# A hybrid decoder layer on eight cores: fewer idle products in the last expert steps, tables made on the chip, one turned block written earlier

## The chip, the cores and the metric

The kernel runs on the 8 cores of one Trainium2 chip, with no exchange between them. The time is device time of the slowest core, in microseconds (us). TensorE is called PE here, VectorE DVE, ScalarE ACT, GpSimd POOL, SyncE SP.

## The reference

One layer for 512 tokens of width 1024, in float32. It ends in a lookup of single-neuron experts: for each token and each of 8 heads, 16 of 16384 experts are chosen and their rows of `emb_u` and `emb_v` used.

```python
h = rmsnorm(x, g_mix[i])
proj = h @ w_in[i]                      # retention q, k, v, gate; window q, k, v
ro = silu(rg) * head_layernorm(retention_chunkwise(rotary(rq), rotary(rk), rv))
so = sliding_window_sink_attention(rmsnorm(sq), rmsnorm(sk), sv, sinks[i])
x = x + concat(ro, so) @ w_out[i]
h = rmsnorm(x, g_ffn[i])
# peer_ffn: q = h @ w_query; scores against 2 x 128 sub keys; the 16 best of each half,
# the 16 best of their sums, softmax gate; then
#   a = h . emb_u[expert];  y = sum_k gelu(a_k) * gate_k * emb_v[expert_k]
x = x + peer_ffn(h, ...)
gate = sigmoid(rmsnorm(x, g_ple[i]) @ w_ple_gate[i])
x = x + gate * (p[i] @ w_ple_proj[i])
# in retention_chunkwise, for head h with gamma = 1 - 2 ** (-5 - h):
# dec[i, j] = gamma ** (i - j) where i >= j, else 0;  w_k[j] = gamma ** (C - 1 - j);  w_q[i] = gamma ** (i + 1)
```

## The kernel before

Each core owns 64 tokens and computes keys and values for the 512 tokens that end with its own (the window `xT_win`). The program has two stages with a barrier between them.

**The mixer** (`mixer`, from L310). SP issues every load: the window, then the weights in units of 1 MB (`Weights.load`, L160) in the fixed order of L427 to L452, with three lists of small constants between them: `consts` (L400: cosines, sines, gains, key weights `wk`, identity), `score_consts` (L402: mask, sinks, `decay`, `wq`) and `late` (L304: `fold`, own x, sub keys, embeddings). PE works through a list written by hand (L549 to L638): key products, window products, retention queries and gate, then the value products (`U_V`, unit 9, and the one after) with the window scores, the turned keys and queries, the retention scores (L592) and the states between them. ACT copies each unit of `U_V` into its high half (L197, `split_hi`) as soon as it has landed, and DVE (L203) makes the low half. DVE rotates keys and queries (L782), finishes the softmax of the window, weighs the turned queries (`rqwT`, L860) and multiplies the retention scores with the decay table (L864). Transposes go through `ident`. At the end x1, the residual of both batches of 32 tokens, is there.

**The experts** (`experts`, from L905). The 64 tokens are two batches of 32, laid out over 128 partitions as 4 groups of heads, so that 2 batches x 2 rounds of heads x 16 experts make 64 steps. `route` (L1213) turns a round's scores into 16 indices: the first alone (L1228), the next seven (L1248), then the other eight (L1205). POOL gathers each step's rows, 128 rows of 8 KB (u and v, 1 MB), in order of steps into 13 buffers (L991), once the buffer's last step is done (`y_done`); the steps 62 and 63 come as u and v halves (L998). The gather of step 9 also waits for the last of the query products (`panel_full`), since its buffer held their weights. In step j, DVE multiplies u with h and sums (`dot`, L1287), ACT takes the gelu (L1169), DVE makes a diagonal of gelu x gate (`weigh`, L1295) and PE multiplies it with v, four products (L1100), each of which the profile records twice. The four query products of 32 tokens (L264, `batch_product`) run ahead of the steps; those of batch 1 wait for the turned x1 of batch 1, which `keep_turned_batch` (L277) writes at the end of `route(0)` (L1273).

The tail: behind each of the steps 56 to 61 (`AWAKE_AT`, L910) PE gets three products of zeros (`keep_awake`, L1062, recorded on L1066), whose result nobody reads; behind step 60 also the embedding's products (L1036). After step 63 come the last residual (L1304), its transpose (L1043), the gate products (L264), the mean squares (L1058), the sigmoid (L1141) and the last two instructions (L1326, L1328).

## Time and profile before

| | us |
|---|---|
| three runs | 322.45, 322.67, 323.51; median 322.67 |
| the profiled execution, its own time | 323.83 |
| its span on the slowest core, core 2 | 322.0 |
| spans of the other cores | 318.5 to 321.0 |
| PE busy | 210.1 (65%) |
| DVE busy | 189.2 (59%) |
| ACT, POOL busy | 78.6, 84.2 |
| granted PE clock, mean over the cores | 0.738 to 0.770 |
| moved by DMA | 100.45 MB, mean 312 GB/s |

The span runs from a core's first instruction to its last. PE's busy time is split over two stages, dense in the mixer and thin in the experts, so its mean says little of either. The windows give the same numbers for one stretch, the timeline the instructions in order of time, with the idle time before each in brackets and what ended it. PEclk 1.00 is the higher of PE's two clock levels, 2.4 GHz, and 0.50 the lower, 1.2 GHz.

### The profile page before, as it was taken

What the parts mean: (1) busy time and instruction counts of PE and PEld (TensorE: products, weight loads), DVE (VectorE), ACT (ScalarE), POOL (GpSimd) and SP (SyncE); (2) the same over time, 40 slices, a digit from 0 to 9 for tenths busy, and PEclk for the clock granted to TensorE, in tenths of its full rate; (3) what the DMA queues carried; (4) which work ended last, traced back from release to release, by engine and by line L of the source; (5) the groups of instructions that cost most, each with busy time, mean ns of one, the idle gap of its engine ahead of it and who ended that gap; (6) DMA issues with size and microseconds to landing.
All of it is one profiled execution on the core that took longest, in us unless ns stands there. A gap on an engine that the chain in (4) does not pass through costs nothing.

```text
span 322.0 us, 4774 instructions; the slowest of 8 cores (318.5 to 322.0 us)
## 1 busy us (share of the span) xinstructions
PE 210.1 (65%) x1846; PEld 110.5 (34%) x1846; DVE 189.2 (59%) x524; ACT 78.6 (24%) x174; POOL 84.2 (26%) x77
## 2 busy tenths in 40 slices
PE   8999998999997582156406644066744333439995
PEld 3688875788544250011100411012300000003334
DVE  2475894610215909888888577868285546545532
ACT  3474318542113021211121211212510000000033
POOL 0000040500001707068305542033256434300000
PEclk9999999999999998555555765555865555557999
DMA  6999999999998999999999999999999999999910
GB/s 127 317 326 303 317 343 337 334 342 338 336 338 301 332 302 336 343 340 339 347 338 336 342 340 346 311 337 347 328 308 350 312 339 337 337 347 336 324 49 18
DMA packets 16583, 100.45 MB, mean 312 GB/s; under 512 B 2480, under 2 KB 3760, under 8 KB 5040
## 3 DMA queue, kind: packets, MB, share of 16 engines
q0 software_dynamic: 9504, 67.11, 61.8%
q1 hardware_dynamic: 7056, 33.03, 31.3%
q8 instruction: 15, 0.25, 0.3%
q14 instruction: 8, 0.07, 0.1%
HBM read 99.87 MB, written 0.26 MB: 311 GB/s over the span
## 4 chain that ended last, share of the span: by engine, by line
DMA 29%; DVE 20%; PE 14%; issue 4%; ACT 2%; DVEq 0%; POOLq 0%
DMA rows<-uv,idx 21%; DMA w_raw<-uv,idx 8%; PE bank L1066 6%; DVE w_raw L1287 3%; PE bank L1100 3%; PE bank L264 3%; DVE rows L1287 2%; DVE few_hit L1244 2%; ACT gelu L1169 1%; DVE diag L1295 1%; DVE top_i L1223 1%; DVE top_i L1258 1%; DVE rest L1251 1%; DVE top_s L1255 1%; DVE pos L1267 1%
## 5 line engine op out<-in xcount | busy, mean ns | idle before, releaser
L1100 PE MATMUL bank<-w_raw,diag 128*32 128x256 f32 x352 | 42.3, 571 | 79.3 <-DVE diag L1295 79.3
L991 POOL DMA_INDIRECT w_raw<-uv,idx x42 | 47.2, 1124 | 80.5 <-PE bank L1100 60.0
L1287 DVE SCALAR_TENSOR_TENSOR w_raw<-w_raw,h 128x1024 f32<-128x1024 f32 x44 | 53.8, 1223 | 16.8 <-DMA w_raw<-uv,idx 16.4
L1100 PEld LDWEIGHTS bank<-w_raw,diag 128*32 128x32 f32 x352 | 8.5, 131 | 109.9 <-DVE diag L1295 107.1
L1169 ACT ACTIVATE gelu<-dots 128x1 f32<-128x1 f32 x64 | 13.0, 203 | 125.4 <-DVE w_raw L1287 83.3
L1295 DVE TENSOR_SCALAR diag<-fold,gelu,gate 128x32 f32<-128x32 f32 x64 | 24.6, 385 | 26.1 <-ACT gelu L1169 26.0
L1100 PE MATMUL bank<-rows,diag 128*32 128x256 f32 x160 | 19.8, 585 | 17.8 <-DVE diag L1295 17.8
L1287 DVE SCALAR_TENSOR_TENSOR rows<-rows,h 128x1024 f32<-128x1024 f32 x20 | 24.4, 1220 | 10.2 <-DMA rows<-uv,idx 10.2
L991 POOL DMA_INDIRECT rows<-uv,idx x20 | 22.4, 1122 | 19.6 <-PE bank L1100 17.2
L1066 PE MATMUL bank<-few_hit 128*128 128x512 f32 x36 | 18.4, 652 | 0.0
L478 PE MATMUL bank<-w_hi,hT 128*128 128x512 f32 x64 | 17.9, 391 | 0.4 <-ACT w_hi L183 0.4
L216 PE MATMUL bank<-w_hi,hT 128*128 128x512 f32 (+1 forms) x48 | 17.1, 370 | 1.1 <-ACT w_hi L197 1.1
L217 PE MATMUL bank<-w_hi,hT 128*128 128x512 f32 (+1 forms) x48 | 16.5, 356 | 0.0
L264 PE MATMUL bank<-w_raw,ownT 128*32 128x256 f32 x160 | 13.0, 382 | 5.1 <-DVE ownT L277 3.5
L1100 PEld LDWEIGHTS bank<-rows,diag 128*32 128x32 f32 x160 | 3.9, 134 | 33.6 <-DVE diag L1295 31.4
L478 PEld LDWEIGHTS bank<-w_hi,hT 128*128 128x128 f32 x64 | 11.9, 188 | 3.6 <-issue 1.2
L220 PE MATMUL bank<-w_lo,hT 128*128 128x512 f32 (+1 forms) x48 | 11.0, 357 | 0.2 <-DVE w_lo L203 0.2
L235 PE MATMUL bank<-w_raw,ownT 128*64 128x256 f32 x96 | 10.8, 381 | 0.0
L478 PE MATMUL bank<-w_lo,hT 128*128 128x512 f32 x32 | 10.5, 390 | 0.0
L216 PEld LDWEIGHTS bank<-w_hi,hT 128*128 128x128 f32 x48 | 9.1, 189 | 3.3 <-ACT w_hi L197 1.4
L771 DVE SCALAR_TENSOR_TENSOR hT<-space,gcol,hT 128x512 fp32r<-128x512 f32 x8 | 5.6, 748 | 7.8 <-ACT hT L644 7.8
L1066 PEld LDWEIGHTS bank<-few_hit 128*128 128x128 f32 x36 | 6.9, 206 | 9.4 <-issue 9.4
(206 smaller groups left out, 322.7 us busy)
## 6 DMA issues: line engine op xcount, KB each, us to landing
w_raw<-wts SPq DMA_DIRECT2D x19, 1024.0 KB, 21.0
over_tokens<-wts SPq DMA_DIRECT2D x4, 1024.0 KB, 18.5
over_hi<-wts SPq DMA_DIRECT2D x2, 1024.0 KB, 17.4
space<-xT_win SPq DMA_DIRECT2D x2, 512.0 KB, 7.3
w_raw<-wts SPq DMA_DIRECT2D x2, 512.0 KB, 9.8
space<-xT_win SPq DMA_DIRECT2D x1, 1024.0 KB, 14.0
kq<-wts SPq DMA_DIRECT2D x1, 1024.0 KB, 12.3
over_lo<-wts SPq DMA_DIRECT2D x1, 1024.0 KB, 22.8
```

The source lines that it names most:

```text
L216: pe.matmul(out, ah, bh, start=(start and n == 0), stop=False)
L217: pe.matmul(out, al, bh, start=False, stop=False)
L220: last = pe.matmul(out, ah, bl, start=False, stop=(stop and n == many - 1))
L235: last = pe.matmul(out[half(n), 0:HB], a[:, h * HC + c, :], w.place[u0 + h][:, c * BANK + n * HB:c * BANK + (n + 1) * HB], start=(h + c == ...
L264: last = pe.matmul(out[quarter(q), 0:cols.stop - cols.start], aT[:, k, :], unit(q // 2, k // HC)[:, at + cols.start:at + cols.stop], start ...
L478: last = pe.matmul(kv_bank(b)[:, :], x[:, k, tokens(b)], high[k // HC][:, at], start=(k == 0 and x is hT_hi and high is w.hi), stop=(k == ...
L991: pool.indirect_dma_start(rows[j % ROWS], None, uv, bass.IndirectOffsetOnAxis(idx[:, j:j + 1], 0))\
L1066: pe.matmul(IDLE[:, :], zeros[:, 0:P], zeros, start=True, stop=True)
L1100: last = pe.matmul(Y[b][quarter(q), 0:QW], diag[j % 4][:, :], rows[j % ROWS][:, at:at + QW], start=first, stop=last_step)
L1169: act.activation(gelu[:, j:j + 1], dots[:, j:j + 1], ACT.Gelu).then_inc(gelu_done, 1)
L1287: dve.scalar_tensor_tensor(out=u, in0=u, scalar=1.0, in1=h2[j // BATCH_STEPS][:, :], op0=ALU.mult, op1=ALU.mult, accum_out=dots[:, j:j + 1 ...
L1295: dve.tensor_scalar(diag[j % 4][:, :], fold[:, 0:BT], gelu[:, j:j + 1], gate[:, j:j + 1], ALU.mult, ALU.mult).then_inc(diag_done, 1)
```

## The change

Five edits:

1. The idle products behind steps 56 to 61 become 3, 3, 2, 2, 1 and 2 instead of 3 each: 13 in all instead of 18.
2. Identity, fold and decay table are no longer loaded. POOL writes a grid of column minus partition plus 128 (`grid`, an iota), and DVE makes from it `ident` (where it is 128), `causal` (where it is at least 64) and `fold` (where it is 0 modulo 32) in `make_tables`, at its start.
3. The decay is put into the operands. The last key block is multiplied in place by `wk` on DVE, the turned queries for the scores become `rqwT` divided by its last column (`wq_inv`, a reciprocal), and the scores are multiplied with `causal` alone.
4. PE waits for the new results: `ident_made`, `rk_weighted` before the keys are turned, `rqw_done` at 2 before the retention scores, `fold_made`. The old wait for `rqw_done` at 1 goes.
5. In `route(0)` the turned x1 of batch 1 is written behind the first eight indices, no longer behind the last eight.

The host no longer makes `ident_c`, `fold_c` and `decay_c`. The diff, cut to the kernel's core:

```diff
@@ -301,13 +301,13 @@
         first = (b.gcol[:, :, :], g_cols)
-        late = [(b.fold[:, :], fold_c), (b.own[:, :, :], x_own), (b.keys[:, :, :], keys_t),
+        late = [(b.own[:, :, :], x_own), (b.keys[:, :, :], keys_t),
                 (b.pT[:, :, :], p_t)]
-        mixer(nc, sem, psum, w, b, xT_win, first, qk_gain, sinks, cos_c, sin_c, decay_c, wq_c, wk_c, mask_c, ident_c, late)
+        mixer(nc, sem, psum, w, b, xT_win, first, qk_gain, sinks, cos_c, sin_c, wq_c, wk_c, mask_c, late)
         experts(nc, sem, psum, w, b, uv, out)
...
 
-def mixer(nc, sem, psum, w, shared, xT_win, first, qk_gain, sinks, cos_c, sin_c, decay_c, wq_c, wk_c, mask_c, ident_c, late):
+def mixer(nc, sem, psum, w, shared, xT_win, first, qk_gain, sinks, cos_c, sin_c, wq_c, wk_c, mask_c, late):
 
@@ -364,7 +364,9 @@
         cos, sin = sb("cos", [P, NB, HALF]), sb("sin", [P, NB, HALF])
-        decay, wq, wk = sb("decay", [P, RH, OWN]), sb("wq", [P, HH, OWN]), sb("wk", [P, TB - 1, RH])
+        wq, wk, wq_inv = sb("wq", [P, HH, OWN]), sb("wk", [P, TB - 1, RH]), sb("wq_inv", [P, HH])
+        grid, grid_f, fold_bits = sb("grid", [P, P], I32), sb("grid_f", [P, P]), sb("fold_bits", [P, P], U32)
+        causal = sb("causal", [P, OWN])
         rkT, rqT, rqwT = later(HH, P), later(HH, OWN), later(HH, OWN)
@@ -378,6 +380,7 @@
         ones_set, zeros_set, state_zeroed = sem("ones_set"), sem("zeros_set"), sem("state_zeroed")
+        grid_set, ident_made, fold_made, rk_weighted = (sem(n) for n in ("grid_set", "ident_made", "fold_made", "rk_weighted"))
         inv_done, qk_inv_done, qk_root_done, ret_inv_done, ret_root_done = (
@@ -397,9 +400,8 @@
             sem(n) for n in ("x1_done", "x1T_full", "x1T_done", "sq2_done", "ms2_full", "inv2_done"))
-        consts = [(cos[:, :, :], cos_c), (sin[:, :, :], sin_c), (gqk[:, 0:2], qk_gain), (wk[:, :, :], wk_c),
-                  (ident[:, :], ident_c)]
-        score_consts = [(mask[:, :], mask_c), (sink[:, :], sinks), (decay[:, :, :], decay_c), (wq[:, :, :], wq_c)]
+        consts = [(cos[:, :, :], cos_c), (sin[:, :, :], sin_c), (gqk[:, 0:2], qk_gain), (wk[:, :, :], wk_c)]
+        score_consts = [(mask[:, :], mask_c), (sink[:, :], sinks), (wq[:, :, :], wq_c)]
         ALL_CONSTS, ALL_SCORE_CONSTS, ALL_LATE = 16 * len(consts), 16 * len(score_consts), 16 * len(late)
@@ -496,7 +498,7 @@
             def turn_window():
-                pe.wait_ge(const_landed, ALL_CONSTS)
+                pe.wait_ge(ident_made, 1)
                 pe.wait_ge(qk_ready, 1)
@@ -575,6 +577,7 @@
                         pe.wait_ge(rotated, NB)
+                        pe.wait_ge(rk_weighted, 1)
                         for p in range(HH):
@@ -586,7 +589,7 @@
                         pe.wait_ge(rkT_kept, 1)
-                        pe.wait_ge(rqT_kept, 1)
+                        pe.wait_ge(rqw_done, 2)
                         for p in range(HH):
@@ -608,7 +611,6 @@
             pe.wait_ge(state_kept, 2)
-            pe.wait_ge(rqw_done, 1)
             for i in range(2):
@@ -633,6 +635,7 @@
             pe.wait_ge(sq2_done, BATCHES)
+            pe.wait_ge(fold_made, 1)
             pe.wait_ge(late_landed, ALL_LATE)
@@ -754,6 +757,7 @@
 
+            pool.iota(grid[:, :], pattern=[[1, P]], base=P, channel_multiplier=-1).then_inc(grid_set, 1)
             pool.memset(ones[:, :], 1.0).then_inc(ones_set, 1)
@@ -788,7 +792,21 @@
 
+            def make_tables():
+
+                dve.wait_ge(grid_set, 1)
+                chain.step(dve.tensor_copy(grid_f[:, :], grid[:, :]))
+                chain.step(dve.tensor_scalar(fold_bits[:, :], grid[:, :].bitcast(U32), BT - 1, None, ALU.bitwise_and))
+                chain.settle()
+                dve.tensor_scalar(ident[:, :], grid_f[:, :], float(P), None, ALU.is_equal).then_inc(ident_made, 1)
+                chain.step(dve.tensor_scalar(causal[:, :], grid_f[:, 0:OWN], float(OWN), None, ALU.is_ge))
+                chain.settle()
+                chain.step(dve.tensor_copy(grid_f[:, :], fold_bits[:, :]))
+                chain.settle()
+                dve.tensor_scalar(fold[:, :], grid_f[:, :], 0.0, None, ALU.is_equal).then_inc(fold_made, 1)
+
             dve.memset(masked[:, 0:2, :], 0.0).then_inc(zeros_set, 1)
+            make_tables()
             dve.wait_ge(first_landed, 16)
@@ -830,7 +848,9 @@
             w.split_lo(dve, U_V)
-
+            dve.tensor_tensor(kq[:, TB - 1, :].rearrange("p (h d) -> p h d", d=HD),
+                              kq[:, TB - 1, :].rearrange("p (h d) -> p h d", d=HD),
+                              wk[:, TB - 2, :].unsqueeze(2).broadcast_to([P, RH, HD]), ALU.mult).then_inc(rk_weighted, 1)
 
@@ -856,13 +876,18 @@
                               rden.unsqueeze(2).broadcast_to([P, HH, HD]), ALU.mult).then_inc(mixS_done, 1)
+            chain.step(dve.reciprocal(wq_inv[:, :], wq[:, :, OWN - 1]))
+            chain.settle()
             dve.wait_ge(rqT_kept, 1)
             dve.tensor_tensor(rqwT[:, :, :], rqT[:, :, :], wq[:, :, :], ALU.mult).then_inc(rqw_done, 1)
+            dve.wait_ge(rqw_done, 1)
+            dve.tensor_tensor(rqT[:, :, :], rqwT[:, :, :], wq_inv[:, :].unsqueeze(2).broadcast_to([P, HH, OWN]), ALU.mult)\
+               .then_inc(rqw_done, 1)
             for odd in range(2):
...
                 at = slice(odd * HH, (odd + 1) * HH)
-                dve.tensor_tensor(attn[:, at, :].rearrange("p h i -> p (h i)"), psum[6 + odd][:, 0:2 * P],
-                                  decay[:, at, :].rearrange("p h i -> p (h i)"), ALU.mult).then_inc(attn_done, 1)
+                dve.tensor_tensor(attn[:, at, :], psum[6 + odd][:, 0:2 * P].rearrange("p (h i) -> p h i", h=HH),
+                                  causal[:, :].unsqueeze(1).broadcast_to([P, HH, OWN]), ALU.mult).then_inc(attn_done, 1)
 
@@ -907,8 +932,7 @@
     EMBED_AT = (BATCH_STEPS - 2, STEPS - 4)
-    AWAKE_AT = range(STEPS - 8, STEPS - 2)
-    AWAKE = 3
+    AWAKE = {STEPS - 8: 3, STEPS - 7: 3, STEPS - 6: 2, STEPS - 5: 2, STEPS - 4: 1, STEPS - 3: 2}
     LAST = 2
@@ -1059,10 +1083,10 @@
 
-            def keep_awake():
+            def keep_awake(products):
 
                 pe.wait_ge(zeros_set, 1)
-                for n in range(AWAKE):
+                for n in range(products):
                     pe.matmul(IDLE[:, :], zeros[:, 0:P], zeros, start=True, stop=True)
@@ -1102,8 +1126,8 @@
                     embedding(EMBED_AT.index(j))
-                if j in AWAKE_AT:
-                    keep_awake()
+                if j in AWAKE:
+                    keep_awake(AWAKE[j])
             turn_residual(1)
@@ -1246,7 +1270,9 @@
                 dve.tensor_copy(idx[:, r * TOPK + 1:r * TOPK + HALF_PICKS], few_sel[:, 1:HALF_PICKS]).then_inc(idx_done, 1)
-
+                if r == 0:
+                    dve.wait_ge(x1T_full, 1)
+                    keep_turned_batch(dve, ownT[:, :, batch(1)], X1T, gcol[:, 1, :]).then_inc(x1T_done, 1)
                 for p in range(2):
@@ -1268,9 +1294,6 @@
                 dve.tensor_scalar(negb[:, :], best[:, 0:1], -1.0, None, ALU.mult).then_inc(negb_done, 1)
-                if r == 0:
-                    dve.wait_ge(x1T_full, 1)
-                    keep_turned_batch(dve, ownT[:, :, batch(1)], X1T, gcol[:, 1, :]).then_inc(x1T_done, 1)
                 dve.wait_ge(exp_done, r + 1)
```

Three places of the order of instructions, as the program has them before and with the change.

PE, the expert steps 58 to 63 (L1100 and L1124 are a step's four products, L1066 and L1090 the idle ones, L1036 and L1060 the embedding's), before:

```order
L1100 MATMUL bank3<-rows2,diag2 32x256 x4
L1066 MATMUL bank7<-few_hit 128x512 x3
L1100 MATMUL bank3<-rows3,diag3 32x256 x4
L1066 MATMUL bank7<-few_hit 128x512 x3
L1100 MATMUL bank3<-w_raw6,diag0 32x256 x4
L1036 MATMUL bank0<-kq,pT 32x256 x8
L1066 MATMUL bank7<-few_hit 128x512 x3
L1100 MATMUL bank3<-w_raw7,diag1 32x256 x4
L1066 MATMUL bank7<-few_hit 128x512 x3
L1100 MATMUL bank3<-w_raw8,diag2 32x256 x4
L1100 MATMUL bank3<-w_raw0,diag3 32x256 x4
```

and with the change:

```order
L1124 MATMUL bank3<-rows2,diag2 32x256 x4
L1090 MATMUL bank7<-few_hit 128x512 x2
L1124 MATMUL bank3<-rows3,diag3 32x256 x4
L1090 MATMUL bank7<-few_hit 128x512 x2
L1124 MATMUL bank3<-w_raw6,diag0 32x256 x4
L1060 MATMUL bank0<-kq,pT 32x256 x8
L1090 MATMUL bank7<-few_hit 128x512
L1124 MATMUL bank3<-w_raw7,diag1 32x256 x4
L1090 MATMUL bank7<-few_hit 128x512 x2
L1124 MATMUL bank3<-w_raw8,diag2 32x256 x4
L1124 MATMUL bank3<-w_raw0,diag3 32x256 x4
```

Behind steps 58, 59, 60 and 61 (buffers `rows2`, `rows3`, `w_raw6`, `w_raw7`) the counts fall from 3 to 2, 2, 1 and 2; nothing else moves.

DVE, `route(0)`, where the turned x1 (L277, `ownT`) stood before, behind the last eight indices:

```order
L1199 TENSOR_TENSOR hit<-hit,top_f 128x256
L1202 TENSOR_REDUCE sel<-hit 128x16
L1205 SCALAR_TENSOR_TENSOR idx<-sel 128x8
L1270 TENSOR_SCALAR negb<-best 128x1
L277 TENSOR_TENSOR ownT<-bank,gcol 128x2x4x32
L1275 RECIPROCAL inv<-total 128x1
L1277 TENSOR_SCALAR gate<-expd,inv 128x16
L1287 SCALAR_TENSOR_TENSOR w_raw,dots<-w_raw,h_0 128x1024
```

and where it stands with the change, behind the seven indices of the first half:

```order
L1268 SCALAR_TENSOR_TENSOR few_hit,few_sel<-iota,few_pos,few_idx 128x64 x7
L1272 CAST idx<-few_sel 128x7
L277 TENSOR_TENSOR ownT<-bank,gcol 128x2x4x32
L1277 MATCH_REPLACE rest<-top_s,bank 128x128 x2
L1281 MAX top_s<-rest 128x8 x2
L1284 MAX_INDEX top_i<-top_s,rest 128x8 x2
L1234 TENSOR_TENSOR cand<-top_s 128x256
```

One instruction has moved ahead of the whole second half of the routing.

SP, the loads of the mixer around unit 9 (the second `w_raw0` load, the first value unit), before:

```order
L436 DMA wk<-wk_c 128x24
L436 DMA ident<-ident_c 128x128
L173 DMA w_raw5<-wts 128x2048
L173 DMA w_raw6<-wts 128x2048
L440 DMA mask<-mask_c 128x256
L440 DMA sink<-sinks 128x4
L440 DMA decay<-decay_c 128x512
L440 DMA wq<-wq_c 128x256
L173 DMA w_raw7<-wts 128x2048
L173 DMA w_raw8<-wts 128x2048
L173 DMA w_raw0<-wts 128x2048
```

and with the change:

```order
L438 DMA wk<-wk_c 128x24
L173 DMA w_raw5<-wts 128x2048
L173 DMA w_raw6<-wts 128x2048
L442 DMA mask<-mask_c 128x256
L442 DMA sink<-sinks 128x4
L442 DMA wq<-wq_c 128x256
L173 DMA w_raw7<-wts 128x2048
L173 DMA w_raw8<-wts 128x2048
L173 DMA w_raw0<-wts 128x2048
```

Identity and decay no longer stand ahead of the value unit. The fold, 64 KB, is gone from behind it.

## Rows read from the trace of the kernel before

**Rows 1.** The page: its first line
```profile
span 322.0 us, 4774 instructions; the slowest of 8 cores (318.5 to 322.0 us)
```

**Rows 2.** Windows of core 2: length, busy of each engine, PEclk, DMA share, GB/s
```profile
102.00:106.00 4.00, 3.25 (x54) 1.73 (x54) 3.68 (x28) 2.55 (x3) 2.06 (x2) 1.00 0.70 242
...
106.00:300.00 194.00, 92.47 (x808) 30.80 (x801) 130.15 (x384) 30.59 (x90) 72.86 (x64) 0.60 0.99 335
...
305.00:308.00 3.00, 3.00 (x27) 1.42 (x18) 2.88 (x6) 0.79 (x3) 0.00 (x0) 1.00 0.57 234
```

**Rows 3.** Timeline of core 2, the tail: start, us, engine, line, operation, idle before
```profile
290.40 4.23 PE L1066 MATMUL bank<-few_hit 128*128 128x512 f32 x6
...
294.56 0.64 PE L1100 MATMUL bank<-rows,diag 128*32 128x256 f32 x8
...
295.13 2.84 PE L1066 MATMUL bank<-few_hit 128*128 128x512 f32 x6
...
304.36 0.30 DVE L1295 TENSOR_SCALAR diag<-fold,gelu,gate 128x32 f32<-128x32 f32 x1 [0.27 <-ACT gelu L1169]
...
305.04 1.05 PE L1036 MATMUL bank<-kq,pT 128*32 128x256 f32 x16
...
307.28 0.65 DVE L1295 TENSOR_SCALAR diag<-fold,gelu,gate 128x32 f32<-128x32 f32 x2
...
312.13 1.07 PE L1100 MATMUL bank<-w_raw,diag 128*32 128x256 f32 x16
```

**Rows 4.** Spans of the cores: the second longest
```profile
core 7: 321.0 us, clock 0.742
```

**Rows 5.** Timeline of core 6 (two rows), then core 7: last diagonals, last products
```profile
304.78 0.65 DVE L1295 TENSOR_SCALAR diag<-fold,gelu,gate 128x32 f32<-128x32 f32 x2
...
308.58 1.07 PE L1100 MATMUL bank<-w_raw,diag 128*32 128x256 f32 x16
...
305.78 0.65 DVE L1295 TENSOR_SCALAR diag<-fold,gelu,gate 128x32 f32<-128x32 f32 x2
...
311.09 1.07 PE L1100 MATMUL bank<-w_raw,diag 128*32 128x256 f32 x16
```

**Rows 6.** Waits of PE, core 2, 0 to 122 us: in total, times, longest
```profile
PE bank L216 <- ACT w_hi L197: 1.1, 1, 1.1
```

**Rows 7.** DMA issues: size, median us to landing
```profile
decay<-decay_c SPq DMA_DIRECT2D x1, 256.0 KB, 11.6
...
fold<-fold_c SPq DMA_DIRECT2D x1, 64.0 KB, 19.6
```

**Rows 8.** Timeline of POOL, core 2: gathers of steps 1 and 9
```profile
104.86 0.94 POOL L991 DMA_INDIRECT w_raw<-uv,idx  x1 [1.69 <-DVE idx L1248]
...
120.99 0.94 POOL L991 DMA_INDIRECT w_raw<-uv,idx  x1 [7.54 <-PE bank L264]
```

**Rows 9.** Timeline of PE, core 2: query product of the second batch starts
```profile
110.86 1.50 PE L264 MATMUL bank<-w_raw,ownT 128*32 128x256 f32 x24 [3.49 <-DVE ownT L277]
```

**Rows 10.** Timeline, core 2: DVE at the start, POOL's first product
```profile
5.78 1.41 DVE L771 SCALAR_TENSOR_TENSOR hT<-space,gcol,hT 128x512 fp32r<-128x512 f32 x2 [4.38 <-ACT hT L644]
...
10.51 1.29 DVE L189 TENSOR_TENSOR w_lo<-w_raw,w_hi 128x512 fp32r<-128x512 f32 x2 [3.31 <-ACT w_hi L183]
...
39.98 1.59 POOL L753 TENSOR_TENSOR space<-kq,wk 128x512 f32<-128x512 f32 x1 [5.68 <-DVEq L789]
```

**Rows 11.** Timeline of DVE, core 2, in the mixer
```profile
57.02 1.29 DVE L838 TENSOR_TENSOR masked<-bank,mask 128x512 f32<-128x512 f32 x2 [2.79 <-PE bank L510]
...
78.10 0.76 DVE L864 TENSOR_TENSOR space<-bank,decay 128x256 f32<-128x256 f32 x2 [8.43 <-PE bank L592]
```

**Rows 12.** Windows of core 2, then its timeline: gate products of batch 0
```profile
107.00:111.00 4.00, 0.51 (x8) 0.14 (x8) 3.59 (x15) 0.40 (x2) 2.85 (x4) 1.00 0.98 342
...
126.00:127.00 1.00, 0.00 (x0) 0.00 (x0) 0.96 (x11) 0.00 (x0) 0.90 (x1) 0.50 1.11 377
...
224.72 3.64 PE L264 MATMUL bank<-over_tokens,ownT 128*32 128x256 f32 x32
```

## The prediction

> **What bounds the kernel now.** I read the page first: core 2 sets the span, 322.0 us [rows 1]. The profiled execution took 323.83 us, 1.8 us more than this span, and lies 1.16 us above the median of the three runs, 322.67. Then the windows [rows 2]. From 106 to 300 us the DMA engines are 99% busy at 335 GB/s: the gathers of the expert rows are the bound of the middle, and neither PE nor DVE is. Between 102 and 106 us the share is 0.70, so 1.2 us of DMA time go unused: the weights have run out and the gathers are only starting. From 305 to 308 us the share is 0.57; the last rows are in by about 307.6 us, and the span runs 14 us longer.
>
> What holds those 14 us is in the timeline of the tail [rows 3]. From step 56 on PE is never idle. Step 57's four products start at 294.56 us, three idle products at 295.13, step 58 at 297.90 (295.13 + 2.77), so a step costs 3.34 us, of which an idle product is 2.77 / 3 = 0.92 us and the step's own work 0.57. The last rows' diagonals are ready at 307.58 and 307.93 us, yet PE starts step 62 at 312.13. It is 4.5 us behind its inputs, and it is behind them by its own idle products. So in the last six steps the bound has passed from the DMA to PE.
>
> **Edit 1: idle products 18 to 13.** Nothing but the counts changes: 3, 3, 2, 2, 1, 2. All five removed ones lie behind step 57, where the clock is already up, so they are 5 x 0.92 = 4.6 us if PE stays the bound. Step by step on core 2: step 58 stays at 297.90; step 59 starts at 297.90 + 0.57 + 1.85 = 300.32; step 60 at 302.74; the embedding's products (312.13 - 294.56 - 5 x 3.34 = 0.87 us of PE's time) and one idle product bring step 61 to 302.74 + 0.57 + 0.87 + 0.92 = 305.10, behind its diagonal at 304.66; step 62 comes to 307.52 and finds its diagonal 0.06 us short. Step 62 and 63 thus move from 312.13 to about 307.63: 4.5 us. I take 4.3, as the second halves of the last two rows may land up to 308 us [rows 2]. On core 7 [rows 4] both last diagonals are there at 306.43 and the pair of steps would start at 311.09 - 4.62 = 306.47: the full 4.6. On core 6 the same sum gives 303.96 with diagonals at 305.11 and 305.43, so it gains 3.6, but it is not the slowest [rows 5]. Ends: 3.6 and 4.6. The order on PE behind step 63 is the same, so the rest moves with it.
>
> **Edit 2: three constants fewer.** Identity and fold are 64 KB each, the decay table 256 KB [rows 7]: 393 kB, at 335 GB/s [rows 2] 1.17 us of DMA time. What it buys depends on who waits. The stream's end is set by the moment from which gathers flow, the second one at 104.86 us on core 2 [rows 8], plus the gathers' work, and that moment hangs on the mixer's chain, not on the DMA. In the mixer PE waits once for weights, 1.1 us on core 2, for a copy that waits for its unit [rows 6]; of the three constants identity and decay, 328 kB or 0.98 us, stand ahead of that unit in SP's queue. So core 2's mixer, and its gathers, come 1.0 us earlier. Where a core had no such wait, the weights run dry 1.17 us sooner and the gap at 102 to 106 us swallows part: between 0 and 1.17, I take 0.5, as the gap before was not all idle and can swallow no more than it has left.
>
> The Trainium skill ("DMA: Bandwidth & Descriptors", "Anatomy of one DMA") gives each DMA a fixed part of about 2 us besides its bytes. By it the three removed ones would be worth up to 6 us more. With a share of 0.99 while many transfers are in flight [rows 2], the trace has these fixed parts overlapped, and I don't count them.
>
> **Edit 3: tables made at the start.** DVE gets six instructions of at most 128x128. It is idle from 1.40 to 5.78 us and again for 3.31 us before 10.51 [rows 10]. Two instructions of 128x512 take 1.41 us there, so I bound one of the new ones by 0.7 us and take 0.25 (a quarter of the elements and some overhead): about 2 us with their waits, inside the first 4.4. They wait for POOL's new iota. The loader instruction that the order puts ahead of POOL's first product now stands ahead of the iota; its cost isn't seen, since POOL waited 5.68 us there anyway [rows 10], so it is between 0 and 5.7. Even at 5.7 the tables are done near 9 us, the two queued DVE instructions by 10.3, and the next one started at 10.51: cost 0. If that cover were gone, PE's products with the low halves of the keys would wait.
>
> **Edit 4: key weights and the factor.** DVE's one more product of 128x512 before the scores is 0.65 us by half of the 1.29 of two such [rows 11]; it lies in a wait of 2.79 us for PE. A reciprocal, and a second query product of about 0.4 us, on which the retention scores now wait, lie in the wait of 8.43 us ahead of the attention products [rows 11]: by the same row DVE is free at 69.67 us, and PE comes some 6 us after both have ended. The mask in place of the decay table keeps size and count of those products. Cost 0; without cover 1.5 us.
>
> **Edit 5: turned x1 behind eight indices.** PE's query products of batch 1 wait 3.49 us for this instruction [rows 9]; its input has been there long before, so PE now runs through and the gather of step 9 (120.99, [rows 8]) can go 3.5 us earlier. DVE does 0.45 us more before the second half of its first routing, whose indices are not due before that gather. But nine gathers are then in the queue, 9 x 3.1 us, and the DMA has no gap after 106 us [rows 2]. What is late next is the DMA itself: worth 0 at the end, up to 3.5 if the queue ran dry, which no row shows.
>
> **Sum.** Core 2: 322.0 - 4.3 - 1.0 = 316.7. Core 7: 321.0 - 4.6 - 0.5 = 315.9. The profiled execution would take 316.7 + 1.8 = 318.5, 5.3 us less; taken off the median, 317.4. A run without core 2's late unit gains 5.1: 317.6. I say **317.5 us**.
>
> **Rivals.**
> 1. *The stream gives nothing and PE catches its inputs.* The gap at 102 to 106 us takes all of edit 2 and the slowest core gains like core 6, 3.6: 322.67 - 3.6 = 319.1. For it: how close the new step 62 is to its diagonal on three cores. Against: the cores with the longest spans are those where PE is furthest behind.
> 2. *The clock falls in the tail; slower.* Fewer idle products might not hold PE at the full clock. At the lower of the two levels (1.2 instead of 2.4 GHz) everything on PE doubles. The gate products of batch 0 ran there, 16 of them 3.64 us [rows 12]; scaled to the last batch's (32 of 192 and 32 of 64 columns) that is an estimated 7.3 us instead of 3.6, all on the path. A fall at step 61 adds 1 x 0.57 for it, 2 x 0.92 for its idle products and 2 x 0.57 for the last steps: 7.1 us, 324.6. A fall behind step 63 alone costs 3.6: 321.1. It makes the change slower when it comes before step 62. Against it: PE was idle for 3.49 us [rows 9] and the window round it still has clock 1.00; the fall came only at 126 us, after a long pause [rows 12], and on core 2 the new tail has pauses of 0.1, on core 6 of about 1.5 us. The Trainium skill ("TensorE: Matmul & The Clock Gate", "HAM oscillation — how this bites in real kernels") says that waits between groups of products let the gate drop, and that each group then starts cold. By that rule the thinner spacing is a risk and this rival's time would come out.
> 3. *The start is delayed.* With all upper ends, 5.7 for the loader, 1.6 for the iota (POOL's whole product [rows 10]) and 6 x 0.7, and 1.4 for the two queued instructions, from POOL's first at 0.8 us, DVE is 3.2 us late at 10.51, and the mixer up to as much: 320.5.
> 4. *Edit 5 pays.* If gathers had been held up, the stream ends up to 1.5 us earlier, 316.0.
>
> **Numbers.** Forecast 0.70, rival 1 0.12, rival 2 0.08, rival 3 0.05, rival 4 0.05. About 0.3%, 1 us, is what a measurement of this kernel tells from no change. Range: down to rival 4, 316.0; up past rival 1, as bounds of edits 1 and 2 add to 3.6 + 0, and some way to rival 3: 320.0. Faster 0.89, same 0.04 (a late fall of the clock, a start wholly delayed), slower 0.07.
>
> **What would show it.** Right: step 62 starts within 0.3 us of its diagonal on the slowest core; clock 1.00 from step 57 to the gate products; the end follows step 63's products by the same 9 us; PE's wait of 3.49 gone and the gather of step 9 near 117 us, the DMA's end moved by 1 us or less. Wrong: PE still behind at step 62, a clock below 1.00 in the tail, DVE's first low-half instruction later than 5.8 us with PE waiting for it, or a second gather later than before.

## The result, and the profile after

The changed kernel takes 319.4 us (median of four runs, 318.11 to 319.61), the kernel before 322.67 in the runs shown ahead. The ratio is 0.9892, with a 95% interval of 0.9861 to 0.9922: 3.5 us less (2.5 to 4.5), where I forecast 5.2. Some executions, whatever the kernel, run several per cent longer with a lower clock on cores of one die; they are left out of all figures here. The profiled execution took 319.59 us; its span on the slowest core, now core 6, is 317.6 us, where [rows 1] has 322.0.

Two things said ahead have to be put right. The host still makes `ident_c`, `fold_c` and `decay_c` and passes them; only their three loads into the chip are gone. And the gather that waits for the query products is the ninth, step 8 when steps are counted from 0 as everywhere else; the parts ahead call it step 9. Eight gathers stand before it. I call it the ninth gather below.

The page of the changed kernel, its first line and the chain of waits that ended last:

```profile
span 317.6 us, 4762 instructions; the slowest of 8 cores (314.4 to 317.6 us)
...
DMA 39%; DVE 12%; issue 5%; PE 5%; POOL 4%; ACT 2%; POOLq 1%; DVEq 0%; ACTq 0%
```

The same line of the page of before:

```profile
DMA 29%; DVE 20%; PE 14%; issue 4%; ACT 2%; DVEq 0%; POOLq 0%
```

PE's share of the chain fell from 14% to 5%.

The timeline of PE and DVE on core 6, the tail:

```profile
302.71 0.64 PE L1124 MATMUL bank<-w_raw,diag 128*32 128x256 f32 x8 [0.34 <-DVE diag L1318]
303.28 1.98 PE L1090 MATMUL bank<-few_hit 128*128 128x512 f32 x4
...
306.66 0.66 DVE L1318 TENSOR_SCALAR diag<-fold,gelu,gate 128x32 f32<-128x32 f32 x2
...
307.01 0.64 PE L1124 MATMUL bank<-w_raw,diag 128*32 128x256 f32 x8 [1.75 <-DVE diag L1318]
308.11 0.64 PE L1124 MATMUL bank<-w_raw,diag 128*32 128x256 f32 x8 [0.46 <-DMA w_raw<-uv,row_idx]
...
308.81 0.49 DVE L1327 TENSOR_TENSOR x<-bank,x 128x128 f32<-128x128 f32 x2 [1.50 <-PE bank L1124]
...
309.96 1.51 PE L264 MATMUL bank<-over_tokens,ownT 128*32 128x192 f32 x32 [0.27 <-DVE ownT L1333]
```

These rows answer to [rows 3]. There, PE had no idle time in brackets and ran step 62 4.5 us behind its diagonal. Now the last three steps have a releaser in brackets: step 61 waits 0.34 us for its diagonal, step 62 waits 1.75 us, and step 63 waits 0.46 us for a transfer, the v half of its own rows (`w_raw<-uv,row_idx`). Step 62 starts with its diagonal; nothing is left that fewer idle products could give on this core. From the residual (308.81) to the end it is 8.8 us. Before, on core 2, the residual started here:

```profile
313.27 0.49 DVE L1304 TENSOR_TENSOR x<-bank,x 128x128 f32<-128x128 f32 x2 [5.34 <-PE bank L1100]
```

From there to the end it was 322.0 - 313.27 = 8.7 us, so nothing changed behind step 63.

The windows of core 6 in the same profile (columns as in [rows 2]):

```profile
102.00:104.00 2.00, 2.00 (x44) 1.18 (x36) 1.93 (x17) 1.92 (x3) 0.43 (x1) 1.00 0.48 115
...
304.00:306.00 2.00, 1.26 (x3) 0.20 (x2) 0.49 (x1) 0.20 (x1) 0.00 (x0) 1.00 0.66 244
...
310.00:314.00 4.00, 4.00 (x123) 3.38 (x127) 0.34 (x3) 1.54 (x3) 0.00 (x0) 1.00 0.01 4
```

The granted clock, third from the end of each row, is 1.00 through the gate products, in spite of the pause of 1.75 us. And the gap ahead of the stream of gathers, 0.70 over 4 us in [rows 2], is still there: 0.48 from 102 to 104 us.

### The profile page after: what moved, and what is told of

Read it like the earlier page. It is cut to its first block, busy times and chain, and to the rows that moved or that the text cites. A ratio compares the mean times of both kernels' runs of the same rounds, so it can differ in the third digit from the quotient of the medians.

```text
span 317.6 us, 4762 instructions; the slowest of 8 cores (314.4 to 317.6 us)
## 1 busy us (share of the span) xinstructions
PE 204.8 (64%) x1836; PEld 109.0 (34%) x1836; DVE 193.2 (61%) x533; ACT 78.4 (25%) x174; POOL 88.4 (28%) x78
## 4 chain that ended last, share of the span: by engine, by line
DMA 39%; DVE 12%; issue 5%; PE 5%; POOL 4%; ACT 2%; POOLq 1%; DVEq 0%; ACTq 0%
DMA w_raw<-uv,idx 28%; DMA w_raw<-uv,row_idx 11%; POOL w_raw L1015 2%; PE bank L264 2%; PE bank L1124 2%; DVE few_hit L1268 1%; POOL rows L1015 1%; DVE w_raw L1310 1%; DVE rows L1310 1%; ACT gelu L1193 1%; POOL w_raw L1022 1%; DVE diag L1318 1%; DVE top_i L1247 1%; POOLq L940 1%; PE bank L1060 1%
## 5 line engine op out<-in xcount | busy, mean ns | idle before, releaser
L1124 PE MATMUL bank<-w_raw,diag 128*32 128x256 f32 x352 | 43.4, 581 | 85.5 <-DVE diag L1318 85.1
L1015 POOL DMA_INDIRECT w_raw<-uv,idx x42 | 48.6, 1156 | 74.6 <-PE bank L1124 62.9
L1124 PEld LDWEIGHTS bank<-w_raw,diag 128*32 128x32 f32 x352 | 8.6, 133 | 117.3 <-DVE diag L1318 117.1
L1318 DVE TENSOR_SCALAR diag<-fold,gelu,gate 128x32 f32<-128x32 f32 x64 | 25.6, 399 | 24.0 <-ACT gelu L1193 23.9
L1124 PE MATMUL bank<-rows,diag 128*32 128x256 f32 x160 | 19.2, 569 | 18.3 <-DVE diag L1318 18.3
L1015 POOL DMA_INDIRECT rows<-uv,idx x20 | 25.1, 1255 | 19.7 <-PE bank L1124 17.2
L1124 PEld LDWEIGHTS bank<-rows,diag 128*32 128x32 f32 x160 | 3.9, 132 | 33.9 <-DVE diag L1318 31.6
L1090 PE MATMUL bank<-few_hit 128*128 128x512 f32 x26 | 13.9, 664 | 0.0
L264 PE MATMUL bank<-w_raw,ownT 128*32 128x256 f32 x160 | 11.8, 382 | 1.2 <-issue 1.2
L469 PE MATMUL bank<-masked 128*128 128x512 f32 x14 | 8.8, 798 | 1.5 <-DVE masked L808 1.5
```

Source lines behind the costliest of these rows:

```text
L264: last = pe.matmul(out[quarter(q), 0:cols.stop - cols.start], aT[:, k, :], unit(q // 2, k // HC)[:, at + cols.start:at + cols.stop], start ...
L1015: pool.indirect_dma_start(rows[j % ROWS], None, uv, bass.IndirectOffsetOnAxis(idx[:, j:j + 1], 0))\
L1090: pe.matmul(IDLE[:, :], zeros[:, 0:P], zeros, start=True, stop=True)
L1124: last = pe.matmul(Y[b][quarter(q), 0:QW], diag[j % 4][:, :], rows[j % ROWS][:, at:at + QW], start=first, stop=last_step)
L1318: dve.tensor_scalar(diag[j % 4][:, :], fold[:, 0:BT], gelu[:, j:j + 1], gate[:, j:j + 1], ALU.mult, ALU.mult).then_inc(diag_done, 1)
```

## The experiments

Theory T: the gain is PE's own idle products, and it ends where the last rows land; the removed loads and the moved instruction give nothing. Rival R: the removed bytes give 1.2 us. Rival C: the clock falls if the idle products get too few. All ratios are to the kernel before, run on the same chip in the same job; 0.0031 is 1 us. Where a run is set against the change, two such ratios are compared, and the difference is known to about 1.1 to 1.5 us either way.

The table below has, for all fourteen kernels, means over the eight cores of the one profiled execution of each, from the timelines and windows: the start of the second gather, the end of the last diagonals, the start of the last residual, the time from there to the core's end, and the DMA share from 98 to 108 us.

| kernel | 2nd gather | last diagonals done | residual | from there | share |
|---|---|---|---|---|---|
| before | 103.0 | 305.7 | 311.2 | 8.9 | 0.92 |
| the change | 103.1 | 305.4 | 306.9 | 8.8 | 0.85 |
| e1, spacing only | 102.7 | 305.6 | 307.3 | 8.8 | 0.95 |
| e2, all but spacing | 102.5 | 305.7 | 310.8 | 8.9 | 0.90 |
| e3, edit 5 only | 103.1 | 305.4 | 310.5 | 8.9 | 0.94 |
| e4, loads restored | 102.8 | 305.2 | 306.8 | 8.9 | 0.93 |
| e5, before, one gather less | 102.4 | 301.9 | 309.9 | 8.9 | 0.96 |
| e6, the change, one gather less | 102.9 | 302.0 | 305.7 | 8.8 | 0.85 |
| e7, no idle products | 102.7 | 305.0 | 307.0 | 10.9 | 0.87 |
| e8, nine | 102.7 | 305.4 | 306.9 | 10.1 | 0.88 |
| e12, twelve | 102.8 | 305.7 | 307.3 | 10.6 | 0.87 |
| e11, fifteen | 102.7 | 305.3 | 307.7 | 8.9 | 0.87 |
| e9, 0.59 MB more | 102.7 | 306.1 | 307.7 | 8.8 | 0.98 |
| e10, first index delayed | 104.5 | 307.2 | 309.0 | 8.8 | 0.66 |

**e1_spacing_only.** The kernel before with edit 1 alone.

```diff
-    AWAKE_AT = range(STEPS - 8, STEPS - 2)
-    AWAKE = 3
+    AWAKE = {STEPS - 8: 3, STEPS - 7: 3, STEPS - 6: 2, STEPS - 5: 2, STEPS - 4: 1, STEPS - 3: 2}
```

> The kernel before with edit 1 alone (3, 3, 2, 2, 1, 2 idle products). Theory T, the whole gain is PE's own idle products and ends where the last v half lands: 3.5 us less than before, ratio 0.989, and step 63 starts about 1.2 us behind its diagonal, released by the last gather. Rival R, the removed bytes give about 1.2 us of the gain: 2.3 us less, ratio 0.993.

0.9882 (0.9852 to 0.9911), 3.8 us: the whole gain of the change.

**e2_all_but_spacing.** The change with three idle products behind each of the six steps.

```diff
-    AWAKE = {STEPS - 8: 3, STEPS - 7: 3, STEPS - 6: 2, STEPS - 5: 2, STEPS - 4: 1, STEPS - 3: 2}
+    AWAKE = {STEPS - 8: 3, STEPS - 7: 3, STEPS - 6: 3, STEPS - 5: 3, STEPS - 4: 3, STEPS - 3: 3}
```

> The changed kernel with three idle products behind each of the steps 56 to 61 again, so edits 2 to 5 alone. T: no change against the kernel before, within 0.5 us (ratio 0.998 to 1.002), the first gather at its old mean of 100.2 us. R: 1.2 us less, ratio 0.996. A delayed start would show as more than before, with the first gather later.

0.998 (0.996 to 1.0001): edits 2 to 5 together are worth 0.6 us, with anything from 0 to 1.3 left open by this run alone.

**e3_turned_only.** The kernel before with edit 5 alone.

```diff
                 dve.tensor_copy(idx[:, r * TOPK + 1:r * TOPK + HALF_PICKS], few_sel[:, 1:HALF_PICKS]).then_inc(idx_done, 1)
+                if r == 0:
+                    dve.wait_ge(x1T_full, 1)
+                    keep_turned_batch(dve, ownT[:, :, batch(1)], X1T, gcol[:, 1, :]).then_inc(x1T_done, 1)
...
-                if r == 0:
-                    dve.wait_ge(x1T_full, 1)
-                    keep_turned_batch(dve, ownT[:, :, batch(1)], X1T, gcol[:, 1, :]).then_inc(x1T_done, 1)
```

> The kernel before with edit 5 alone. T: no change at the end, within 0.5 us, though PE's wait for the turned x1 is gone; the end of the stream does not move, since nine gathers are queued. Rival, the tenth gather was late before: 1.5 us less or more.

0.9993 (0.9973 to 1.0014): nothing that can be measured.

**e4_loads_restored.** The change, with the bytes of the three constants (393 kB) loaded at their old places in SP's list into tiles that nobody reads.

```diff
+        spare = [sb("spare_ident", [P, P]), sb("spare_decay", [P, RH, OWN]), sb("spare_fold", [P, P])]
-        late = [(b.own[:, :, :], x_own), (b.keys[:, :, :], keys_t),
+        late = [(spare[2][:, :], fold_c), (b.own[:, :, :], x_own), (b.keys[:, :, :], keys_t),
...
-        consts = [(cos[:, :, :], cos_c), (sin[:, :, :], sin_c), (gqk[:, 0:2], qk_gain), (wk[:, :, :], wk_c)]
+        consts = [(cos[:, :, :], cos_c), (sin[:, :, :], sin_c), (gqk[:, 0:2], qk_gain), (wk[:, :, :], wk_c),
+                  (spare[0][:, :], ident_c)]
-        score_consts = [(mask[:, :], mask_c), (sink[:, :], sinks), (wq[:, :, :], wq_c)]
+        score_consts = [(mask[:, :], mask_c), (sink[:, :], sinks), (spare[1][:, :, :], decay_c), (wq[:, :, :], wq_c)]
```

> The changed kernel with the three constants (393 kB) loaded again, at their old places, into tiles that nobody reads. T: as the changed kernel, within 0.3 us, because the gap ahead of the second gather takes the bytes: 3.5 us less than before. R: 1.2 us longer than the changed kernel, so 2.3 us less than before.

0.9897 (0.9864 to 0.993), 0.2 us above the change, known to 1.5 us either way. The three loads cost nothing that can be measured. The times alone leave room for my term of 0.5 to 1.0 us; what speaks against it is the means of the table, taken up below. The Trainium skill ("DMA: Bandwidth & Descriptors", "Anatomy of one DMA") gives a DMA issued by GpSimd a fixed part of about 2 us. These three are issued by SP; if the same held for each of them and added up, they would be worth an estimated 6 us, and this run shows no such sum where many transfers are in flight.

**e5_before_gather_less** and **e6_after_gather_less.** The kernel before and the change, both without the gather of step 60; the step works on what lies in the buffer.

```diff
+    SKIPPED = STEPS - 4
...
+                if j == SKIPPED:
+                    continue
                 if j % TOPK in HANDED_ON:
...
-                else:
+                elif j != SKIPPED:
                     dve.wait_ge(landed[j % ROWS], 16 * (j // ROWS + 1))
```

> The kernel before without step 60's gather (its 1 MB of rows isn't fetched, and the step works on the rows that lie in the buffer). Theory T, PE's own idle products set the tail: although the rows of steps 61 to 63 come one gather (3.1 us) earlier, step 62 still starts where PE's queue lets it, near 312 us on the slowest core; gain 0 to 1.0 us, ratio 0.997 to 1.000. Theory D, the last transfers set the end even here: 2 to 3.1 us less, ratio 0.990 to 0.994.

1.0 (0.9981 to 1.0019). Three microseconds of transfers less, and the kernel before takes the same time. The timeline of core 7, its slowest, of this run:

```profile
302.68 0.65 DVE L1298 TENSOR_SCALAR diag<-fold,gelu,gate 128x32 f32<-128x32 f32 x2
...
307.44 0.64 PE L1103 MATMUL bank<-w_raw,diag 128*32 128x256 f32 x8
308.01 2.84 PE L1069 MATMUL bank<-few_hit 128*128 128x512 f32 x6
310.78 1.07 PE L1103 MATMUL bank<-w_raw,diag 128*32 128x256 f32 x16
```

The last diagonals are there at 303.33 us (302.68 + 0.65) and PE comes to step 62 at 310.78, 7.5 us late, without a bracket anywhere. In the table the diagonals moved by 3.8 us; the residuals by 1.3 on the mean, which the medians of the runs don't bear out.

> The changed kernel without step 60's gather (as in the run before: its rows aren't fetched). Theory T: in the changed kernel the last rows and no longer PE bound the end, so one transfer less (3.1 us) gives 1.0 to 2.8 us over the change, until PE's 13 idle products bound again; 316.7 to 318.5 us where the change has 319.5, ratio to the kernel before 0.981 to 0.986. Rival P, PE still bounds the end: at most 0.5 us under the change, ratio 0.987 or more.

0.9856 (0.9841 to 0.9871), 1.2 us under the change (0.1 to 2.3): there the same transfer does count. The mean residual of the table agrees, 1.2 us earlier. How far it counts is on core 0 of this run, the slowest:

```profile
303.74 0.64 PE L1127 MATMUL bank<-w_raw,diag 128*32 128x256 f32 x8
304.31 1.98 PE L1093 MATMUL bank<-few_hit 128*128 128x512 f32 x4
306.23 1.07 PE L1127 MATMUL bank<-w_raw,diag 128*32 128x256 f32 x16
```

Brackets are gone again: with the rows 3.4 us earlier, PE's 13 idle products bound the end. So in the change the two bounds lie about 1 us apart, and the last rows are the later one.

**e7_no_idle**, **e8_fewer_idle** and **e12_twelve.** The change with 0, 9 and 12 idle products (e12 is one fewer, behind step 61).

```diff
-    AWAKE = {STEPS - 8: 3, STEPS - 7: 3, STEPS - 6: 2, STEPS - 5: 2, STEPS - 4: 1, STEPS - 3: 2}
+    AWAKE = {}                                                                             # e7
+    AWAKE = {STEPS - 8: 3, STEPS - 7: 3, STEPS - 6: 1, STEPS - 5: 1, STEPS - 3: 1}         # e8
+    AWAKE = {STEPS - 8: 3, STEPS - 7: 3, STEPS - 6: 2, STEPS - 5: 2, STEPS - 4: 1, STEPS - 3: 1}   # e12
```

> The changed kernel with no idle products at all. Rival 2 of the prediction in its pure form: the tail has pauses of over 2 us between steps, the granted clock is 0.50 in the tail, each step's products take 1.1 instead of 0.6 us and the 32 gate products double; 3 to 7 us over the change, 322.5 to 326.5 us. If it stays at the full clock: the change's time or up to 0.5 us less, since the last rows bound the end.

0.9979 (0.9962 to 0.9996), 2.8 us above the change. On core 6 of this run a step's products take 1.08 us and the gate products 2.79, the lower clock:

```profile
300.52 1.08 PE L1124 MATMUL bank<-w_raw,diag 128*32 128x256 f32 x8 [2.29 <-DVE diag L1318]
...
309.62 2.79 PE L264 MATMUL bank<-over_tokens,ownT 128*32 128x192 f32 x32 [0.26 <-DVE ownT L1333]
```

> The changed kernel with 3, 3, 1, 1, 0 and 1 idle products, 9 in all instead of 13. Theory T, the last rows bound the end already: 0 to 0.7 us under the change, ratio 0.987 to 0.990, with step 62 behind its diagonal on every core. Rival P, PE still bounds: 4 x 0.92 = 3.7 us less. Clock rival: a granted clock under 1.00 from 302 us on and 321 us or more.

0.9954 (0.9933 to 0.9976), 2.0 us above the change. I had expected up to 0.7 below it; rival C is what happened. In the table the last diagonals and the residual are the same to 0.1 us, and the stretch behind it is 1.3 us longer. The clock fell on four of the eight cores (0, 4, 6 and 7) and held on the others.

> The changed kernel with 3, 3, 2, 2, 1 and 1 idle products, one fewer, behind step 61. Where PE bounds (one or two of the cores) 0.9 us less, elsewhere nothing: 0 to 0.4 us under the change if the clock holds. Clock rival: the pause before step 62 or 63 grows by up to 0.9 us, the granted clock falls in the gate products of at least one core as with 9 idle products, and the time is 1 to 3 us over the change.

0.9931 (0.9899 to 0.9962), 1.3 us above the change. By the times alone that could be nothing (they leave 1.4 us either way), and the executions spread from 319.1 to 323.1 us where those of the change lie between 318.1 and 319.6; the profiled one, 322.93, is near the upper end. What the profile shows is rival C. One product of 0.92 us less, and the granted clock fell on five of the eight cores (0 to 4) between 304 and 310 us. PE on core 3, the slowest, of this run, and below it the windows of the same core:

```profile
303.30 1.12 PE L1090 MATMUL bank<-few_hit 128*128 128x512 f32 x2
306.09 0.64 PE L1124 MATMUL bank<-w_raw,diag 128*32 128x256 f32 x8 [1.66 <-DVE diag L1318]
307.19 0.77 PE L1124 MATMUL bank<-w_raw,diag 128*32 128x256 f32 x8 [0.46 <-DMA w_raw<-uv,row_idx]
...
309.30 2.79 PE L264 MATMUL bank<-over_tokens,ownT 128*32 128x192 f32 x32 [0.26 <-DVE ownT L1333]
```

```profile
304.00:306.00 2.00, 0.42 (x1) 0.00 (x0) 1.42 (x4) 0.35 (x2) 0.00 (x0) 1.00 0.31 125
306.00:308.00 2.00, 1.41 (x16) 0.34 (x16) 0.34 (x3) 1.72 (x3) 0.00 (x0) 0.89 0.03 12
308.00:310.00 2.00, 1.39 (x14) 0.92 (x18) 0.99 (x4) 0.69 (x4) 0.00 (x0) 0.50 0.00 0
310.00:314.00 4.00, 4.00 (x48) 2.66 (x44) 0.32 (x2) 0.52 (x2) 0.00 (x0) 0.50 0.01 4
```

Steps 62 and 63 start no later against their inputs than in the change, and the gate products then take 2.79 us for 1.51 there. The pause ahead of step 62 is 1.66 us, in the change 1.75 on core 6: the length of that one pause doesn't tell the two apart. Within e12 it does, 1.22 to 1.83 us on the five cores that fell and at most 0.99 on the three that held; in e8 it doesn't, as core 5 held the clock over pauses of 2.23 and 1.03 us and core 6 lost it behind pauses of 1.58 and 0.94. Nor does PE's work ahead of it decide by itself:

```profile
294.00:300.00 6.00, 3.98 (x36) 1.13 (x34) 2.85 (x7) 0.41 (x2) 0.00 (x0) 1.00 0.99 339
300.00:304.00 4.00, 1.82 (x14) 0.61 (x18) 3.51 (x9) 1.09 (x4) 0.00 (x0) 1.00 0.87 292
```

This is core 3 of e8, where PE was busy for 5.80 us of these ten and the clock stayed at 1.00 to the end; on core 3 of e12 it was busy for all ten and fell. What decides core by core is not shown. What the runs show is how often it happens: with 13 idle products (the change, e1, e4, e6, e9, e10) the gate products take 1.51 us on all 48 cores profiled, with 12 they take longer on five of eight, with nine on four of eight, with none on all eight.

**e11_sixteen** (the name miscounts: 15 idle products). Two of the five are back, behind steps 58 and 59.

```diff
-    AWAKE = {STEPS - 8: 3, STEPS - 7: 3, STEPS - 6: 2, STEPS - 5: 2, STEPS - 4: 1, STEPS - 3: 2}
+    AWAKE = {STEPS - 8: 3, STEPS - 7: 3, STEPS - 6: 3, STEPS - 5: 3, STEPS - 4: 1, STEPS - 3: 2}
```

> The changed kernel with 3, 3, 3, 3, 1 and 2 idle products, 15 in all: two of the five are back, behind steps 58 and 59. Theory T, PE's own queue bounds the slowest core until it meets its inputs: 2 x 0.92 = 1.85 us back on a core that PE bounds, but the change ended where its inputs come, so part of it is hidden: 0.5 to 1.9 us over the change, ratio 0.991 to 0.995, and step 62 behind its diagonal again on most cores. If only the tail behind the diagonals counted: as the change, 0.989.

0.9904 (0.9868 to 0.9941), 0.4 us above the change, with an interval from 0.8 below it to 1.6 above. The profile says more: on six cores PE is behind its inputs again, where in the change it is on one, and the mean residual starts 0.8 us later. Of 1.85 us put back, less than half shows, as T has it.

**e9_extra_load.** The change with 0.59 MB more, at the end of SP's list.

```diff
+            sp.dma_start(spare[:, :], w.wts[U_G][:, 0:1152]).then_inc(first_landed, 16)
```

> The changed kernel with one more load, 0.59 MB into a tile that nobody reads, at the end of SP's list before the gathers. Theory S, the stream of gathers is anchored by the moment the first indices are ready, and bytes ahead of it fill a gap in which the DMA idles anyway: 0 to 0.6 us over the change. Theory B, bytes are what counts: 0.59 MB at 335 GB/s is 1.76 us over the change, ratio to the kernel before 0.994 to 0.996.

0.9917 (0.9888 to 0.9946), 0.8 us above the change, between the two expectations and with an interval that reaches both. The windows of core 6, first of this run, then of the change:

```profile
98.00:108.00 10.00, 9.29 (x182) 6.08 (x186) 8.57 (x50) 2.55 (x3) 4.29 (x5) 1.00 0.96 307
```

```profile
98.00:108.00 10.00, 9.49 (x192) 6.32 (x194) 8.37 (x49) 2.55 (x3) 4.07 (x5) 1.00 0.76 227
```

The added bytes went into the gap: over the eight cores the share rose from 0.85 to 0.98 of ten microseconds, 1.3 us of the 1.76. That fills it. The last diagonals end 0.7 us later in the table, which suggests that bytes beyond the gap delay the stream; the times don't settle it.

**e10_delay.** The change with three writes of zeros ahead of the first routing.

```diff
+                if r == 0:
+                    for _ in range(3):
+                        chain.step(dve.memset(few_hit[:, :, :], 0.0))
+                        chain.settle()
```

> The changed kernel with three writes of zeros (128x512 on DVE, about 0.5 us each) ahead of the first routing, so that the first index comes 1.4 to 1.6 us later and nothing else changes. Theory S: the first two gathers and then the whole stream move by as much, 1.3 to 1.7 us over the change, ratio 0.993 to 0.995. Theory B: the DMA engines still have weights to move or catch up later; at most 0.4 us over the change.

0.993 (0.9903 to 0.9957), 1.2 us above the change, known to 1.3 us either way. In the table the second gather comes 1.4 us later and the last diagonals 1.8 us later: the stream hangs on the moment of the first indices.

No run that does all the work beat the change by more than the measurement tells: e1 alone does the same. Nine products or none are worse, twelve very likely so, and fifteen are no better.

## Why the prediction was right, and where its sum was off

**Who bounds the tail: right.** e5 and e6 are the pair that shows it. The same transfer taken out is worth nothing before (0.6 us either way) and 1.2 us after (0.1 to 2.3).

**Edit 1, 4.3 us: right mechanism, term perhaps 0.5 us too large.** The spacing gave 3.8 us alone, with an interval of 2.9 to 4.8 that holds my 4.3. In the two profiled executions the residual of the slowest core came 4.5 us earlier (313.27 to 308.81), as worked out; but my sum was made on an execution 1.16 us above the median, whose core 2 was late at step 62, and in a usual one PE is less far behind. Step 62 then met its diagonal, and step 63 the v half of its rows, 0.46 us later. From the full 4.6 I had taken 0.3 off for that transfer; the medians want some 0.8. Two slips of the sums change little: core 6 would gain 3.5 by its own rows (308.58 - 305.11), not 3.6, and rival 3 is 320.7, not 320.5. Rival 4's 1.5 us has no working behind it.

**Edit 2, 0.5 to 1.0 us: wrong, at most a few tenths.** This is the step that failed. I read core 2's wait of 1.1 us for its value unit [rows 6] as something the three constants caused, and took 1.0 us off core 2's end for it and 0.5 off the others. The first half has some support: in the five kernels that load the constants (before, e1, e3, e4, e5) four of 40 cores have a wait of 1.0 us or more there, and in the nine that don't, none of 72 (0.6 at most). But such a wait is rare, and cores come late without it too: cores 6 and 7 of the change have their second gather at 104.13 and 104.34 us and no such wait above 0.2. The mean second gather is at 102.9 us in the four kernels with the constants loaded (before, e1, e3, e4) and 102.7 in the six without, apart from e9 and e10 (the change, e2, e7, e8, e11, e12); the last diagonals end at 305.5 and 305.4. The removed 1.17 us of transfers show up instead as idle DMA time: a mean share of 0.94 from 98 to 108 us with them (those four), 0.87 without. That is some 0.6 us of the 1.17 on view. The means speak against a term of 0.5 to 1.0; the times of e2 (0 to 1.3 us for edits 2 to 5) and e4 don't exclude it by themselves. My own argument said that the stream hangs on the first indices and not on bytes, and e10's second gather and last diagonals bear it out; I should have let it decide the term, as rival 1 does.

**Rival 1** came nearest: 319.1 us against 319.4, by its two parts. The gap took edit 2, and PE caught its inputs on seven of eight cores.

**Rival 2** didn't happen, but it was nearer than the 0.08 I gave it suggests. One product fewer and it comes on five of eight cores (e12). Its price for a fall behind step 63 was worked out as 3.6 us; on core 3 of e12 the time from residual to end is 13.1 us (321.1 - 308.00) where it was 8.8, so 4.3. My reasons against it, a single pause of 3.49 us [rows 9] that left the clock up and new pauses of 1.5 us at most, were not the ones that decide; that the clock held with 13 is partly luck, as nothing in my working told 13 from 12. The Trainium skill ("TensorE: Matmul & The Clock Gate", "HAM oscillation — how this bites in real kernels") says that waits between groups of products let the gate drop, in a case with longer waits than any of this tail. e7, e8 and e12 agree, with waits of 2.94 us and less; the change itself, with waits of 0.34, 1.75 and 0.46 us between its last groups and a granted clock of 1.00, shows that such waits need not do it.

**Edit 3, 0: right**, with room. DVE and POOL on core 6 of the changed kernel, at the start:

```profile
0.85 0.23 POOL L760 IOTA grid<- 128x128 int32 x1 [0.40 <-POOLq L1459]
```

```profile
1.32 0.16 DVE L798 CAST grid_f<-grid 128x128 f32<-128x128 int32 x1
...
2.27 0.23 DVE L806 TENSOR_SCALAR fold<-grid_f 128x128 f32<-128x128 f32 x1
6.16 1.41 DVE L775 SCALAR_TENSOR_TENSOR hT<-space,gcol,hT 128x512 fp32r<-128x512 f32 x2 [3.66 <-ACT hT L647]
```

Six instructions take 0.16 to 0.23 us each and are done at 2.5 us. The loader instruction that I had bounded at 5.7 us held nothing up: POOL's iota runs at 0.85 us. DVE then waits 3.66 us more for what it waited for before [rows 10].

**Edit 4, 0: right.** The key block takes 0.69 us (0.65 forecast) with 1.79 us of waiting behind it, reciprocal and second query product 0.17 and 0.42 us with 7.90 us behind them:

```profile
52.84 0.69 DVE L851 TENSOR_TENSOR kq<-kq,wk 128x512 f32<-128x512 f32 x1
55.31 1.48 DVE L858 TENSOR_TENSOR masked<-bank,mask 128x512 f32<-128x512 f32 x2 [1.79 <-PE bank L512]
...
68.49 0.42 DVE L884 TENSOR_TENSOR space<-space,wq_inv 128x256 f32<-128x256 f32 x1
76.81 0.76 DVE L889 TENSOR_TENSOR space<-bank,causal 128x256 f32<-128x256 f32 x2 [7.90 <-PE bank L595]
```

**Edit 5, 0 at the end: right**, though the middle was not as told. I put the ninth gather near 117 us. Its mean is 117.1, but no core is near it: it goes at 111.8 to 114.3 us on cores 4 to 7 and at 120.6 to 121.4 on cores 0 to 3. On four cores PE did not run through as I had said (the last section). Neither moves the end, since the DMA has no gap there: eight gathers, not nine, stand before it, 8 x 3.1 = 24.8 us of transfers.

## What to carry to other kernels

Work put in to hold the clock is itself a queue: once the inputs come faster than it drains, it is the bound, and each unit of it is worth its full time until the next bound, here the landing of the last rows, about 1 us later than PE's own work. How few will do can't be read from one pause; step down one at a time and look at the granted clock of every core. Bytes taken away ahead of a stream that starts on a computed value bought nothing measurable here, as a gap stood before it, and one late core of one profile is not a cost to subtract.

## What was not expected of the hardware

On cores 0 to 3 of the changed kernel PE runs the query products of the second batch in small groups, with about a microsecond between them that waits for nothing the profile shows. Core 0, PE's timeline, and below it the windows of that core:

```profile
107.45 0.59 PE L264 MATMUL bank<-w_raw,ownT 128*32 128x256 f32 x3 [0.80 <-issue]
108.89 0.41 PE L264 MATMUL bank<-w_raw,ownT 128*32 128x256 f32 x2 [0.85 <-issue]
110.33 0.42 PE L264 MATMUL bank<-w_raw,ownT 128*32 128x256 f32 x2 [1.03 <-issue]
```

```profile
110.00:112.00 2.00, 0.65 (x4) 0.35 (x4) 1.27 (x3) 0.00 (x0) 1.70 (x2) 1.00 0.99 283
112.00:114.00 2.00, 1.21 (x12) 0.66 (x13) 0.00 (x0) 0.77 (x2) 0.10 (x1) 0.67 1.01 303
114.00:116.00 2.00, 2.00 (x24) 1.49 (x20) 0.30 (x1) 1.19 (x2) 0.00 (x0) 0.50 0.96 295
```

The clock falls behind these stalls (0.67, then 0.50), and the wait of 3.49 us that edit 5 removed [rows 9] is given back there. It takes all four cores of one die in each of the eleven kernels with edit 5, 2.6 to 5.6 us in sum on each: 0 to 3 in the change, 4 to 7 in e2, e3 and e4 (ninth gather at 119 to 123 us there, at 111 to 114 on the other die). In the three kernels without edit 5 no core has more than 1.7 us of it. It begins while the first gathers fill the DMA engines (share 0.99); what holds the instructions up was not tried and stays open.

With five of 18 idle products removed the granted clock is 1.00 on all eight cores from 294 to 314 us; with six removed it is down to 0.54 or less on five of them between 308 and 310 us. With nine removed it fell on four, no more than with six. That one product can be enough, and that three more then change so little, was not expected.
